# Three gate/up weight buffers in the expert stage of a two-layer mixer + MoE kernel, with the weight loads held back between the norm's stores and the first token gather

## The edit

- Gate/up weights get three buffers (`gu_piece`, pair e uses buffer (e+2) % 3). The third lies in three pieces of the arena, so that half of its loads are three smaller DMAs (two of 8 KB and 4 KB, 4 KB per partition). `xgT` and `yt` move to units 8 to 15. Down weights keep two buffers, with the turns swapped.
- In layer 0 the gate/up weights of pair 1 and half of pair 2's are loaded at `c_o`, the down weights and the first half of pair 0's at `o_n`. Behind the norm's stores only the second half of pair 0's gate/up follows. Then SP waits for the landing of the first gather (`e_xg[0]`), and after it loads the rest: pair e+3's gate/up by halves as `gate_up(e)` ends its halves (`e_GU` now counts halves), pair e+2's down after `down(e)`. In layer 1 all of pairs 0 and 1 is loaded ahead of the gather, pair 2's gate/up behind it.
- The loads of `aw[0]` and `aw[1]` stand behind the last down load, `aw[2]` behind the reads of `yk_dram`.
- The loops of the expert stage are written out on all engines, and POOL passes the columns of row numbers straight to the indirect DMAs.
- ACT loads the table set `natural_log_exp_and_others` by hand ahead of the norms and gates, and all norms work tile by tile.
- In the mixer, the transposes of v and k move from before the decay banks to between the first products of the triangular inverse, and DVE takes the first differences before it normalises q and k.

The diff, cut to its core:

```diff
-        gu = [units(18 + 16 * s, 16).rearrange("p (h k n) -> p h k n", h=2, k=KT) for s in range(2)]
+        gu_piece = [[[(18 + 16 * j + 8 * c, 8)] for c in range(2)] for j in range(2)] + \
+                   [[[(78, 8)], [(74, 4), (92, 2), (98, 2)]]]
+        gu_units = [[[a + i for a, n in gu_piece[j][c] for i in range(n)] for c in range(2)] for j in range(3)]
+
+        def gu_of(j):
+
+            return lambda h, k: units(gu_units[j][k // 4][4 * h + k % 4])
...
-        xgT = [units(78 + 2 * s, 2).rearrange("p (k t) -> p k t", k=KT) for s in range(2)]
-        yt = [units(74 + 2 * s, 2) for s in range(2)]
+        xgT = [units(12 + 2 * s, 2).rearrange("p (k t) -> p k t", k=KT) for s in range(2)]
+        yt = [units(8 + 2 * s, 2) for s in range(2)]
...
+        def gu_turn(L, e):
+
+            j = (e + 2) % 3
+            return j, (NPAIR // 3 + (j == 2)) * L + e // 3 + 1
+
+        def dn_turn(L, e):
+
+            return (e + 1) % 2, NPAIR // 2 * L + e // 2 + 1
...
+            def load_piece(j, c, src, done):
+
+                src = src.rearrange("p (h k n) -> p h k n", h=2, k=KT)[:, :, 4 * c:4 * c + 4, :]
+                if len(gu_piece[j][c]) == 1:
+                    sp.dma_start(units(*gu_piece[j][c][0]).rearrange("p (h k n) -> p h k n", h=2, k=4), src)\
+                        .then_inc(done, 16)
+                else:
+                    for (a, n), h, k in zip(gu_piece[j][c], (0, 1, 1), (0, 0, 2)):
+                        sp.dma_start(units(a, n).rearrange("p (k n) -> p k n", k=n), src[:, h, k:k + n, :]).then_inc(done, 16)
+
+            def load_gate_up(L, e, pieces=(0, 1)):
+
+                j, _ = gu_turn(L, e)
+                for c in pieces:
+                    load_piece(j, c, w_gu[L, e, :, :], w_gs[j][c])
+
+            def load_down(L, e):
+                j, _ = dn_turn(L, e)
+                sp.dma_start(dn[j], w_dn[L, e, :, :]).then_inc(w_ds[j], 16)
...
+                load_gate_up(L, 0, (1,))
+                B = NPAIR * L
+                sp.wait_ge(e_xg[0], 16 + 4 * B)
                 if L == 0:
-                    sp.dma_start(dn[0], w_dn[L, 0, :, :]).then_inc(w_ds[0], 16)
-                load_gate_up(1, w_gu[L, 1, :, :])
+                    load_gate_up(L, 2, (1,))
+                    load_down(L, 1)
+                else:
+                    load_gate_up(L, 2)
+
+                for e in range(NPAIR - 2):
+                    if e + 3 < NPAIR:
+                        for c in range(2):
+                            sp.wait_ge(e_GU, 2 * (B + e) + 1 + c)
+                            load_gate_up(L, e + 3, (c,))
+                    sp.wait_ge(e_D, B + e + 1)
+                    load_down(L, e + 2)
                 if L == 0:
-                    sp.dma_start(dn[1], w_dn[L, 1, :, :]).then_inc(w_ds[1], 16)
-
-                B = NPAIR * L
-                with sp.Fori(0, NPAIR // 2 - 1) as i:
-                    for j in range(2):
-                        g_src = w_gu[L, bass.ds(sp.snap(i * 2 + (j + 2)), 1), :, :].rearrange("o p n -> (o p) n")
-                        d_src = w_dn[L, bass.ds(sp.snap(i * 2 + (j + 2)), 1), :, :].rearrange("o p n -> (o p) n")
-                        sp.wait_ge(e_GU, i * 2 + (j + 1 + B))
-                        load_gate_up(j, g_src)
-                        sp.wait_ge(e_D, i * 2 + (j + 1 + B))
-                        sp.dma_start(dn[j], d_src).then_inc(w_ds[j], 16)
-                if L == 0:
-                    sp.wait_ge(e_GU, NPAIR - 1)
-                    sp.dma_start(aw[0], w_qkv[0, :, :, :]).then_inc(ld_wc[0], 16)
+                    for s in range(2):
+                        sp.dma_start(aw[s], w_qkv[s, :, :, :]).then_inc(ld_wc[s], 16)
...
             sp.wait_ge(c_o, 2)
-            load_gate_up(0, w_gu[0, 0, :, :])
+            load_gate_up(0, 1)
+            load_gate_up(0, 2, (0,))
+            sp.wait_ge(o_n, NT)
+            load_down(0, 0)
+            load_gate_up(0, 0, (0,))
             moe_loads(0)
-            for s in (1, 2):
-                sp.dma_start(aw[s], w_qkv[s, :, :, :]).then_inc(ld_wc[s], 16)
             sp.wait_ge(e_D, NPAIR)
+            sp.dma_start(aw[2], w_qkv[2, :, :, :]).then_inc(ld_wc[2], 16)
             sp.dma_start(wo[1], w_out1[:, :, :]).then_inc(ld_wo, 16)
             sp.dma_start(negd, dconst[:, :].rearrange("p (b k) -> p b k", b=2)).then_inc(ld_dist, 16)
             sp.wait_ge(a_pm, 14)
-            load_gate_up(0, w_gu[1, 0, :, :])
-            for s in range(2):
-                sp.dma_start(dn[s], w_dn[1, s, :, :]).then_inc(w_ds[s], 16)
+            load_gate_up(1, 1)
+            for e in range(2):
+                load_down(1, e)
             sp.wait_ge(s_h, 3 * NT)
             routing_loads(1)
+            sp.wait_ge(a_oc, 8)
+            load_gate_up(1, 0, (0,))
             moe_loads(1)
...
+            pe.wait_ge(n_rs, 1)
+            decay_banks(0)
+            decay_banks(1)
+            pe.wait_ge(n_n, 8)
+            key_products(0)
+            key_products(1)
+            for t in range(2, NT):
...
                 chunk_products(pb[t], XX[t], lambda rows, n: eye_c[rows, :]).then_inc(m_t, 1)
+                kv_transposes(2 * t)
+                kv_transposes(2 * t + 1)
...
-                        i = gate_up_products(pb[2 + j % 2], xgT[j % 2], gu[j % 2], range(4 * c, 4 * c + 4))
-                    i.then_inc(e_GU, 1)
+                        b, turn = gu_turn(L, e)
+                        pe.wait_ge(w_gs[b][c], 16 * len(gu_piece[b][c]) * turn)
+                        gate_up_products(pb[2 + j % 2], xgT[j % 2], gu_of(b), range(4 * c, 4 * c + 4)).then_inc(e_GU, 1)
...
+            def load_log_exp():
+
+                nc.scalar.preload_act_table_set("natural_log_exp_and_others")
+
+            def norm_tile(n, t):
+
+                if n:
+                    act.wait_ge(s_x, X_DONE[n] - 8 + 2 * (t + 1))
+                else:
+                    act.wait_ge(ld_yk[t], 16)
+                link(af(JUNK[n], X[:, t, :], ACT.Square, accum_out=ss[:, n, t:t + 1]))
+                if n == 0 and t == 0:
+                    act.wait_ge(ld_c, 16)
+                link(af(lnv[:, n, t:t + 1], ss[:, n, t:t + 1], ACT.Ln, bias=eps_c, scale=LOGD))
+                af(rstd[:, n, t:t + 1], lnv[:, n, t:t + 1], ACT.Exp, scale=-0.5).then_inc(s_rstd, 1)
...
+                for e in range(NPAIR):
+                    if e + 4 < NPAIR:
+                        pool.wait_ge(e_T, B + e + 1)
+                        gather(e + 4, e % 4, gat_i[:, e + 4:e + 5])
+                    pool.wait_ge(e_ya, B + e + 1)
+                    pool.wait_ge(e_yd, B + e + 1)
+                    scatter(e, e, sca_i[:, e:e + 1])
```

168 lines of the change are left out of this document (57 added, 111 removed).

## The program it belongs to

```
def trunk(x, ...):
    for layer in range(2):
        h = rmsnorm(x, norm_mix[layer])
        if layer % 2 == 0:
            x = x + even_mixer(h, ...)      # gated DeltaNet (chunked delta rule) | Hyena, one in/out projection
        else:
            x = x + windowed_gqa(h, ...)    # 16 heads, window 128, sinks, ALiBi
        h = rmsnorm(x, norm_ffn[layer])
        x = x + hier_moe(h, ...)
    return rmsnorm(x, norm_final)

def hier_moe(h, w_group, w_expert, w_gate, w_up, w_down):
    ...                                     # top-1 of 4 groups, top-2 of 8 experts in it
    for g in range(4):
        hg = silu(einsum('td,edf->tef', t, w_gate[g])) * einsum('td,edf->tef', t, w_up[g])
        out = out + einsum('tef,efd->td', hg * comb[:, g, :, None], w_down[g])

def rmsnorm(x, g):
    return x * rsqrt(mean(x * x) + 1e-6) * g
```

## Where the time went without the edit

| | us |
|---|---|
| median of 3 runs (lowest, highest) | 1374.96 (1371.86, 1377.98) |
| the profiled execution, its own time | 1372.55 |
| its span, first to last instruction | 1370.8 |
| PE busy | 1128.3 (82%) |
| DVE, ACT, POOL busy | 373.3, 281.0, 159.1 |
| granted TensorE clock, mean | 0.934 |
| data moved | 273.13 MB, mean 199 GB/s |

### Profiler output for the unedited kernel

One profiled execution on the slowest core, in us unless ns is written; L12 is line 12 of the kernel. 1 busy time (PEld: TensorE's weight loads), 2 busy tenths in 40 slices (PEclk: granted clock), 3 DMA queues, 4 the chain that ended last, 5 costly groups with the idle time before them and its releaser, 6 DMA issues.

```text
span 1370.8 us, 15842 instructions
## 1 busy us (share of the span) xinstructions
PE 1128.3 (82%) x6494; PEld 579.1 (42%) x6494; DVE 373.3 (27%) x854; ACT 281.0 (20%) x584; POOL 159.1 (12%) x191
## 2 busy tenths in 40 slices
PE   5999999998998996697777746997799598777770
PEld 3444444665797644332222213464344432222220
DVE  2511220333666413111111113009811311111114
ACT  4111211305201142111111104006623111111113
POOL 0000000242810000411111000000000222111000
PEclk9999999898999997799999988999999599999996
DMA  9111100000003304699999967006000489999974
GB/s 379 74 62 53 72 0 0 0 0 0 3 4 144 125 31 191 252 422 423 421 423 424 424 264 307 0 8 258 1 16 31 175 356 422 422 422 423 424 323 192
DMA packets 40310, 273.13 MB, mean 199 GB/s; under 512 B 8144, under 2 KB 8912, under 8 KB 18032
## 3 DMA queue, kind: packets, MB, share of 16 engines
q1 hardware_dynamic: 30448, 255.20, 45.1%
q0 software_dynamic: 9792, 16.94, 3.4%
HBM read 265.68 MB, written 23.21 MB: 211 GB/s over the span
## 4 chain that ended last, share of the span: by engine, by line
PE 58%; DMA 27%; DVE 7%; ACT 4%; issue 2%; POOL 1%; SPq 0%; DVEq 0%; POOLq 0%; ACTq 0%
DMA arena<-w_dn_dram 21%; PE bank L578 14%; PE bank L817 8%; PE bank L866 6%; PE bank L996 5%; PE bank L874 5%; PE bank L661 4%; DMA arena<-w_gu_dram 3%; PE bank L619 2%; PE bank L626 2%; DVE arena L1718 2%; PE bank L562 1%; PE bank L521 1%; PE bank L808 1%; PE bank L1000 1%
## 5 line engine op out<-in xcount | busy, mean ns | idle before, releaser
L866 PE MATMUL bank<-arena 128*64 128x512 f32 x1024 | 243.5, 623 | 67.9 <-DMA arena<-w_gu_dram 66.2
L578 PE MATMUL bank<-arena 128*128 128x512 f32 x448 | 194.7, 594 | 0.8 <-ACT arena L1088 0.8
L866 PEld LDWEIGHTS bank<-arena 128*64 128x64 f32 x1024 | 75.8, 142 | 232.1 <-issue 166.0
L874 PE MATMUL bank<-arena 128*64 128x512 f32 x512 | 116.9, 598 | 25.2 <-DMA arena<-w_dn_dram 15.1
L578 PEld LDWEIGHTS bank<-arena 128*128 128x128 f32 x448 | 84.8, 190 | 107.8 <-issue 106.8
L817 PE MATMUL bank<-arena 128*128 128x512 f32 x256 | 113.4, 598 | 0.7 <-ACT arena L1297 0.7
L1643 DVE TENSOR_TENSOR arena<-arena,bank 128x256 f32<-128x256 f32 x32 | 13.5, 421 | 298.3 <-ACT arena L1218 298.3
L874 PEld LDWEIGHTS bank<-arena 128*64 128x64 f32 x512 | 37.1, 136 | 84.6 <-issue 52.1
L817 PEld LDWEIGHTS bank<-arena 128*128 128x128 f32 x256 | 48.0, 192 | 56.6 <-issue 55.0
L1218 ACT ACTIVATE arena<-bank 128x256 f32<-128x256 f32 x32 | 12.3, 384 | 288.2 <-PE bank L866 288.2
L996 PE MATMUL bank<-arena 128*128 128x512 f32 x160 | 68.9, 593 | 0.7 <-ACT arena L1088 0.7
(11 more groups left out here) (252 smaller groups left out, 1265.3 us busy)
## 6 DMA issues: line engine op xcount, KB each, us to landing
arena<-w_gu_dram SPq DMA_DIRECT2D x64, 2048.0 KB, 23.9
arena<-w_dn_dram SPq DMA_DIRECT2D x32, 2048.0 KB, 28.3
arena<-w_in_dram SPq DMA_DIRECT2D x7, 2048.0 KB, 7.8
arena<-w_out_dram SPq DMA_DIRECT2D x2, 4096.0 KB, 20.2
arena<-yk_dram SPq DMA_DIRECT2D x16, 512.0 KB, 7.2
arena<-w_qkv_dram SPq DMA_DIRECT2D x3, 2048.0 KB, 17.9
h_dram<-arena SPq DMA_DIRECT2D x8, 512.0 KB, 2.8
arena<-mconst_dram SPq DMA_DIRECT2D x1, 3072.0 KB, 19.1
```

What stands on the lines that cost most here:

```text
L578: i = mm(pb[m % 4][:, :], wchunk[c % 3][:, k, (m % 4) * P:(m % 4 + 1) * P], HT[:, k, :], start=(k == 0), stop=(k == KT - 1))
L866: i = mm(out[cols, :], xT[:, k, cols], w[:, h, k, :], start=(k == 0), stop=(k == KT - 1))
L874: i = mm(pb[5 + c][cols, :], aT[:, f, cols], w[:, h, f, c * U:(c + 1) * U], start=(f == 0), stop=(f == 1))
```

## Expected

The weight stream was taken to set the expert stages' pace, with PE mostly bounding the rest. Gains of 6.1 + 2.5 + 13.7 + 9.0 = 31.3 us from 1372.55 gave 1341.3, forecast as 1342 us, range 1328 to 1361.

## Measured

Run time went down by 2.6%.

| kernel | median of its runs, us | range | ratio to the kernel before |
|---|---|---|---|
| before | 1374.91 (4 runs) | 1371.86 to 1377.98 | |
| after | 1339.1 (4 runs) | 1338.6 to 1342.07 | 0.9744 [0.9718, 0.977] |
| after, in a later comparison | 1341.4 (5 runs) | 1339.77 to 1343.18 | 0.9776 [0.9759, 0.9794] |

The profiled execution of after took 1338.6 us, its span 1336.4. The forecast was 1342, so the total came out right. A later table sets its terms against runs of single parts; two of them were off, by amounts that nearly cancel, and that they cancel is luck.

What follows compares the result with a forecast made beforehand.

Steps and rivals of the forecast that it cites:

- the stream's start: Expert stages: weight loads start at the first gather's landing, not after pair 0's gate/up; net gain 13.8 and 10.2 us.
- The stream's end: End of each expert stage: PE waits for down(14) ahead of gate_up(15), so the tail costs 8.6 us a layer, 7.3 without clock.
- The clock in the stage: Expert stages: one PE wait of about 4 us a pair slows the products behind; 1.3 us counted per tail, elsewhere hidden.
- That rival (1480): Expert stages: PE stays at half clock, a pair takes 25.3 us; at half of the 32 pairs 1480 us; chance 0.03.
- The scatter: End of the expert stages: without POOL's copy of the row numbers, a gain of 0.9 us per layer.
- `aw` behind the last down weights: End of layer 0's expert stage: these loads are out of the way before the last scatter; otherwise 0 to 5 us.
- Tables and norms: Norms, gates and kernel start: removed table loads gain 7.8 + 1.2 + 4.0 + 0.7 = 13.7 us, bounds 10 to 17.
- The mixer's transposes: Mixer: with k and v transposes moved into the inverse, first decayed product at about 335; gain 9 us, bounds 5 and 11.
- The early start worth nothing: Expert stages: early stream starves in pairs 1 to 3 or gathers hold PE, the tail stays a loss; 1365 us, chance 0.12.
- the free tail: End of the expert stages: slow DMA engines decide, not the load order, so the tail costs nothing; 1325 us, chance 0.08.
- the table load's drain: Norms and gates on ACT: each of seven table loads costs 1.38 us more for its drain; 1332 us, chance 0.08.
- That the change does not take effect: SP's queue holds weights beyond the gather, stream starts as before, transposes gain only 3 us; 1371 us, chance 0.04.

Runs made afterwards that it cites:

- experiment 8: Kernel after with the weights held back until pair 0's gate/up products are done, instead of until the first gather lands: 1359.1 us, ratio 0.9907 to before.
- experiment 1: Kernel after without SP's wait for the first gather, so the held-back loads follow pair 0's at once: 1332.0 us, ratio 0.9706 to before.
- Experiment 2: Kernel after with each pair's down weights issued ahead of the next pair's gate/up, from pair 6 on: 1332.3 us, ratio 0.969 to before.
- experiment 4: Kernel after with the transposes of k and v, copies and normalising back in their old place and order: 1350.8 us, ratio 0.9839 to before.
- experiment 9: Kernel before with only the change's expert-stage part (third gate/up buffer, load order, hold-back, no POOL copy): 1368.3 us, ratio 0.9961 to before.
- experiment 3: Kernel before with only the exp and ln table set loaded at four places, norms keeping their shape: 1355.5 us, ratio 0.9862 to before.
- experiment 10: Kernel before with only the transposes of k and v, their copies and q and k's normalising in their new places: 1366.1 us, ratio 0.9945.

## Looking back

### Why the prediction was right

| term | predicted, us | measured alone, us |
|---|---|---|
| expert stages (start, tail, scatter) | 8.6 | 5.4 (3.2 to 7.6) |
| tables and norms | 13.7, and 1.3 in the next term | 19.0 (15.5 to 22.3), tables only |
| transposes of k and v | 9.0 | 7.6 (4.8 to 10.2); 9.2 with the tables |
| sum | 31.3 | 32.0 |
| the change | | 35.2 and 30.7 in two comparisons |

The expert stages were forecast 3.2 us too high and the tables 4.0 too low (15.0 against 19.0). The mechanisms below hold, but that these two misses cancel in the sum is luck, and with it part of how close 1342 came.

**What bounds it, and the stream's start.** Right in kind: the stage's end follows the stream's start (experiment 8), and PE's lead was enough, since after pair 0 two pairs of layer 0 and three of layer 1 follow each other in 12.5 us each without a wait for weights. Its size was too large. I took 1.9 us a layer for the gathers that join the stream and gave 4 as the bound with the table writes; experiment 8 leaves 3 to 4. With its 8.9 us and the gathers (7.1 to 4.1 us in layer 0, 3.3 to 3.4 in layer 1), 13.8 was 11.9, and 10.2 was 8.9. The prediction takes 3.3 us in both layers "with the weights held back". Layer 0 took 4.1, and experiment 1 took 4.3 without any wait: there too the engines were just done with the weights when the gather was issued. So the faster gather came from loading most of the weights earlier and not from holding the rest back. That step of the prediction was wrong, and the wait itself was a loss.

**The stream's end.** Right in mechanism: 11.2 us of PE behind the last landing where it was 3.8, so 7.4 (predicted 7.3), and 1.7 more when the clock falls in front of `down(14)`, as in one of two executions. Experiment 2 takes it back, though for 7 to 12 us in all and not 2 x 8.6. Added up with 0.6 for the scatters, the terms give 11.9 + 8.9 - 2 x 7.4 + 0.6 = 6.6 us for the expert stages, less where the clock falls in the tail; alone they measured 5.4 (3.2 to 7.6).

**The clock in the stage.** Right in kind. In six executions with this order of loads (after twice, and experiments 1, 4, 8 and 9) each wait of 3.25 to 6.97 us in front of `down` was followed by products of 5.1 to 6.6 us and each of up to 1.97 by 3.65; between 1.99 and 3.12 both occur. By the Trainium skill (TensorE: Matmul & The Clock Gate, "HAM oscillation — how this bites in real kernels") every pair would start cold; the trace of after shows it in 12 of the 32 down products, none of them in a layer's tail, so the stream hides them. That rival (1480) did not occur: the clock was back within the row each time.

**The scatter.** Too large: from the end of the last `down` to the scatter's start it was 1.80 us and is 1.48. The copy of the row numbers had mostly run beside DVE's own copy; 0.3 and not 0.9.

**`aw` behind the last down weights.** Right, at no cost in after: the scatter took 3.44 us there. It costs 1.7 as soon as the tail is gone.

**Tables and norms.** The term that was mis-sized most. "In the last tile 2.6 us go" left out that PE stands behind that chain and had lost its clock in the wait. In layer 0's norm that brought 1.9 us more (experiment 3). The gates gave the opposite. PE started there 2.9 us earlier than before, but at its next wait for POOL of the same 2.18 us it now lost its clock. Rows of after (before, the same transposes took 1.97 us at 286.24 and the products behind them 14.00):

```profile
283.27 2.89 PE L642 MATMUL bank<-arena 128*128 128x128 f32 x16 [2.18 <-POOL arena L1810]
285.95 14.70 PE L653 MATMUL bank<-arena 128*128 128x512 f32 x32
```

That gives back 1.5 of it. The start gave 1.6 in after (four small chains behind the constants) and 2.3 with the norm unsplit, not 0.7. The drain of 1.38 us that the Trainium skill puts behind each load (ScalarE: Activation LUTs, "What ACT_TABLE_LOAD costs") is not seen here: experiment 3 gives 2.56 us for two loads. That experiment's 19 us stand above the 17 that I had called the most, but its interval reaches down to 15.5, so the surplus isn't shown; against the 15.0 of the sum, the clock of PE in layer 0's norm accounts for 1.9 of the 4.0.

**The mixer's transposes.** Right within its bounds, in part by luck. The first decayed product of after is at 332.23, I had said about 335; behind it nothing was lost to ACT's copies. But the 13.2 us that I priced in before (331.0 to 344.25) held about 4 us of half clock that experiment 9's execution doesn't have (339.95).

**The rivals.** The early start worth nothing, the free tail and the table load's drain are refuted by experiments 8, 2 and 3. That the change does not take effect is refuted by the SP rows of after (535.55, at the landing of the gather), and the slower kernel by the result.

### What to carry to other kernels

A stream that sets a stage's pace has two ends. Its start decides only as far as buffers let the next loads follow, and in its last loads the order should be that in which PE uses them. Two edits of a few lines, at the two ends, were worth 21 us here, about four times what the whole rebuilding of the stage had brought (5.4, 3.2 to 7.6).

Holding a large transfer back for a small one is worth a look at when the large one ends: here the two loads fitted in the idle stretch, and the gather was no slower without the wait.

A wait removed in front of PE is to be priced with the products behind it, at both clocks. One profiled execution of before can hold a stretch at half clock that another doesn't (4 us here), so a saving read from it wants a second execution.

### What the runs showed of the hardware

- Where the gathers and small table writes fall into the stream, the DMA engines show a share of 1.00 and 0.99 with 323 and 292 GB/s, and 422 with weights alone. That the small transfers cost more than their bytes is the likely reading, not a tested one.
- The same wait of 2.18 us for POOL, behind the same work, left the clock up in the three kernels without the hand-loaded tables (transposes in 1.97 us, in before and in experiments 9 and 10) and let it fall in eight of nine executions with them (2.38 to 3.20 us). In after the granted clock is 1.00 in the window of 282 to 284 and 0.54 in that of 284 to 286; in before it is 1.00 in all windows from 276 to 292. What differs ahead of it are PE's earlier waits (1.16 us at the gates, 1.28 and 1.49 in experiments 9 and 10, gone with the tables). How that decides it stays open.
- The stage of the experts, the same code in the same order, differs by 1 to 3 us between executions, so single profiles tell only larger differences there.
